# Asking for the weights of unit t + 5 ahead of the other loads of SyncE's slot t

### What is the reference?

```python
def reference(x, ...):
    x = first_block(x, ...)    # layer_ab, layer_c, rms_norm
    return second_block(x, ...)

def layer_ab(x, norm_g, w_in, ...):
    h = rms_norm(x, norm_g)
    g_q, g_k, g_v, g_lr, g_gate, f_q, f_k, f_v, f_f, f_gate = jnp.split(h @ w_in, split_idx, axis=-1)
    ...                        # gla_chunked, forgetting_attention, gates
    return x + jnp.concatenate([o_gla, o_fox], axis=-1) @ w_out

def layer_c(x, norm_g, w_in, ...):
    u, gate = jnp.split(rms_norm(x, norm_g) @ w_in, 2, axis=-1)
    z = jax.nn.gelu(s5_ssm(u, ...))
    z = z * jax.nn.sigmoid(z @ glu_w + glu_b)
    return x + (z * jax.nn.silu(gate)) @ w_out

def second_block(x, ...):
    for l in range(DEPTH):
        proj = jnp.einsum("bsd,de->bse", rmsnorm(x, norm_w[l]), w_in[l])
        ...                    # ssd_branch, conformer_branch, diff_attention_branch
        x = x + jnp.einsum("bse,ed->bsd", y, w_out[l])
    return x
```

### Which lines change?

In SyncE's loop the request for the weights of unit t + 5 is moved from the end of slot t to a place right behind the stores, ahead of the residual, the loads of inputs to convert and the steps of slot t. Nothing else differs.

```diff
             for t in range(NU):
                 if t - 1 in ENDS:
                     store_sp(e, ENDS[t - 1])
+                if t + 5 < NU:
+                    weights_sp(e, t + 5)
                 if UNITS[t][0] in XR_TURN and FIRST[UNITS[t][0]] == t:
                     residual_sp(e, UNITS[t][0])
                 for n in BY_SLOT.get(t + 1, ()):
                     convert_sp(e, n)
                 take(t)
-                if t + 5 < NU:
-                    weights_sp(e, t + 5)
             finish()
```

### What does the profiler show before the change?

How to read it: one execution, slowest core, us unless ns; L and a number is a source line. 1 busy time by engine, 2 the same in 40 slices (tenths; PEclk the granted TensorE clock), 3 DMA queues, 4 the chain that set the end, 5 groups by cost and what they waited for, 6 DMA issues and landing times.

```text
span 3824.2 us, 43173 instructions
## 1 busy us (share of the span) xinstructions
PE 3543.3 (93%) x16018; PEld 2823.8 (74%) x16018; DVE 2132.7 (56%) x3127; ACT 1292.2 (34%) x2014; POOL 153.2 (4%) x100
## 2 busy tenths in 40 slices
PE   7799998979889999999989999998899999999899
PEld 6677776767677788878878776686677877677667
DVE  6655545556565545534343675576665466566664
ACT  4233323334333223423243225424333223432432
POOL 2000000000002000000031000000002000000000
PEclk9899998989999999999999999999999999999899
DMA  4233334445565556645443433344346343334335
GB/s 152 94 113 117 106 125 134 155 162 174 185 233 191 175 180 186 204 161 202 167 160 111 145 133 119 110 132 169 110 145 237 112 150 130 108 122 155 125 131 190
DMA packets 286130, 574.59 MB, mean 150 GB/s; under 512 B 61393, under 2 KB 101089, under 8 KB 285409
## 3 DMA queue, kind: packets, MB, share of 16 engines
q1 hardware_dynamic: 285920, 571.83, 44.9%
HBM read 440.65 MB, written 131.07 MB: 149 GB/s over the span
## 4 chain that ended last, share of the span: by engine, by line
PE 47%; issue 22%; DVE 15%; ACT 7%; DMA 5%; DVEq 2%; POOLq 1%; SPq 1%; ACTq 0%
PE bank L541 31%; PE bank L540 9%; DVE weights_low L466 3%; ACT weights_high L393 2%; DMA arena<-in_s_bc 2%; DVE arena L1947 2%; ACT arena L1889 1%; PE bank L2224 1%; DMA arena<-fm_b 1%; POOLq L452 1%; PE bank L1064 1%; DVE arena L1811 1%; DVE act_low L524 1%; DVE arena L1942 1%; DMA convert_in<-x 1%
## 5 line engine op out<-in xcount | busy, mean ns | idle before, releaser
L541 PE MATMUL bank<-act_high,weights_high 128*128 128x512 f32 x3584 | 1456.3, 406 | 53.7 <-DVE stream_out L513 20.3
L541 PE MATMUL bank<-act_low,weights_high 128*128 128x512 f32 x3584 | 1421.2, 397 | 0.0
L466 DVE TENSOR_TENSOR weights_low<-weights_raw,weights_high 128x1024 fp32r<-128x1024 f32 x528 | 657.0, 1245 | 1287.3 <-ACT weights_high L393 1286.1
L393 ACT ACTIVATE weights_high<-weights_raw 128x1024 fp32r<-128x1024 f32 x528 | 558.0, 1057 | 1615.5 <-PE bank L541 1345.1
L541 PE MATMUL bank<-act_high,weights_low 128*128 128x512 f32 x3584 | 964.7, 390 | 0.0
L541 PEld LDWEIGHTS bank<-act_high,weights_high 128*128 128x128 f32 x3584 | 691.1, 193 | 220.7 <-DVE act_low L524 33.4
L541 PEld LDWEIGHTS bank<-act_low,weights_high 128*128 128x128 f32 x3584 | 689.9, 192 | 140.3 <-issue 3.6
L541 PEld LDWEIGHTS bank<-act_high,weights_low 128*128 128x128 f32 x3584 | 674.1, 188 | 140.5
L540 PE MATMUL bank<-weights_high,act_high 128*128 128x512 f32 x640 | 257.6, 402 | 23.1 <-DVE stream_out L479 18.0
L540 PE MATMUL bank<-weights_high,act_low 128*128 128x512 f32 x640 | 252.5, 394 | 0.0
L2021 DVE SCALAR_TENSOR_TENSOR residual_in<-residual_in,arena 128x512 f32<-128x512 f32 x240 | 180.3, 751 | 20.2 <-issue 1.2
(11 more groups left out here) (314 smaller groups left out, 2986.6 us busy)
## 6 DMA issues: line engine op xcount, KB each, us to landing
weights_raw<-in_w_all SPq DMA_DIRECT2D x528, 512.0 KB, 3.4
convert_in<-mix SPq DMA_DIRECT2D x80, 256.0 KB, 4.4
fm_b<-stream_out SPq DMA_DIRECT2D x72, 256.0 KB, 2.3
mix<-arena SPq DMA_DIRECT2D x64, 256.0 KB, 2.8
x_part<-stream_out SPq DMA_DIRECT2D x48, 256.0 KB, 2.3
residual_in<-x_part SPq DMA_DIRECT2D x12, 1024.0 KB, 6.5
x<-stream_out SPq DMA_DIRECT2D x48, 256.0 KB, 3.1
convert_in<-x SPq DMA_DIRECT2D x48, 256.0 KB, 5.0
```

What stands on the lines that cost most here:

```text
L393: e.activation(WH[:, t % 3, :], RAW[:, t % 3, :], ACT.Copy).then_inc(wh_ready, 1)
L466: e.tensor_tensor(WL[:, t % 3, :], RAW[:, t % 3, :], WH[:, t % 3, :].bitcast(F32), ALU.subtract).then_inc(wl_ready, 1)
L541: return e.matmul(bank[s][:, :], a[:, s * P:(s + 1) * P], h, start=start, stop=stop)
```

### How long did it take before?

| | |
|---|---|
| median of 3 runs (lowest to highest) | 3826.01 us (3822.46 to 3826.14) |
| profiled execution, time and span | 3826.01 us, 3824.2 us |
| granted TensorE clock, share of full speed | 0.97 |
| busy, share of the span: PE, PEld, DVE, ACT, POOL | 93%, 74%, 56%, 34%, 4% |
| loads of weights: count, size, median from issue to landing | 528, 512 KB, 3.4 us |
| chain that ended last: PE, issue, DVE, ACT, DMA | 47%, 22%, 15%, 7%, 5% |

### What did the forecast say?

The prediction took TensorE to bound the kernel. To 3826 us it added 16 and 6 us for the S5 table and 2 us for inputs to convert and S5 blocks with ten loads, 24 in all: 3850 us, from 3828 to 3882.

### What happened to the run time?

The edit cost 1.5% of the run time.

The kernel took 3879.85 us (3874.81 to 3889.24, 4 runs) where the kernel before took 3824.54 us: a ratio of 1.0148, 95% interval 1.0126 to 1.017. It is 55 us slower, where 24 us slower was forecast.

What follows compares the result with a forecast made beforehand.

Steps and rivals of the forecast that it cites:

- the weights are never late: ScalarE's split of the next weights waits 1345.1 us for TensorE, not for the transfer, so asking earlier removes nothing from TensorE's path.
- The S5 table: Load of in_s_bc, read by VectorE in the same unit: 1.2 us in 13 blocks gives 16 us, 2 us in 3 gives 6.
- the term for everything else, 2 us: Inputs to convert and S5 blocks with ten loads in a row: 2 us; most delayed loads have a unit or more.
- The way named in which it could end faster: Table not pushed back, request between a block's last store and next table gone: 16 blocks at 0.5 us, 3818 us; faster 0.08.

### Why the direction was right and the size too small

The main cause: four kinds of loads, the table of the S5 layer (256 KB), the small weights, the residuals and the inputs to convert, were put behind a request that waits for VectorE's split of weights in the same slot and then sends 512 KB of weights, one unit, ahead of them, while those of their readers that wait stand in the same slot or the next. Before, they stood behind the request of one unit earlier, whose wait ends one split earlier. With the four put ahead of the request again, and only the other steps left behind it, the kernel took 3813.4 us against 3821.9 us, so that in the whole the cost of 55 us was gone. In the profiles the units of weights beside which the S5 tables are made were then 15.0 us shorter than in the kernel before, and the rest of the kernel still 6.3 us longer.

- That the weights are never late, so that asking earlier gains nothing, was right. After the change ScalarE waits for TensorE ahead of its splits as it did before (1336.5 us, before 1345.1 us), and no wait for the weights' transfer is among the long ones (4.7 us, once).
- The S5 table, which VectorE reads in the slot of its load, was taken to cost 22 us, because it would be asked for up to 2.3 us later, behind the request, and read 1.2 us later in most blocks. Its units became 23.1 us longer, 17.0 us of it TensorE's wait for VectorE's products. Size and order of events were right: over the 16 blocks the load left on average 1.0 us behind the end of VectorE's split, before 1.3 us ahead of it, and was first used 5.8 us behind that end, before 4.6 us. What the account did not see is that the late start costs so much only with weights right in front, as there were before the change too. With the wait alone at the early place and the weights sent last, the load left 0.7 us behind the split's end, was first used 4.9 us behind it, and these units were only 3.5 us longer.
- The step that failed is the term for everything else, 2 us. It was argued that most of these loads have a unit or more until they are read. The profiles show 35 us outside the table's units. The small weights were overlooked: ScalarE reads them in the slot of their load, and its wait at the third layer's start rose from 2.02 to 7.79 us and held up the split of the large weights. Putting their load ahead took 11 us off a kernel that had the table ahead already. With residuals and inputs to convert alone ahead of the request the kernel took 43 us more than the kernel before, and not 55: another 12 us. VectorE's wait for one kind of residual rose from 2.4 to 11.4 us and ScalarE's for one kind of input from 9.7 to 30.0 us.
- Nor did the sum price what follows a wait of TensorE. Of the 58.3 us between the two profiled spans 35.7 us are longer waits of TensorE, and 22.7 us are the same 16018 matmuls taking longer. In one block of the table matmuls took 0.63 us each instead of 0.39 for some 3 us after a wait of 4.95 us, that is at the lower of the two clock levels (1.2 and 2.4 GHz); in the kernel before they did so for some 1.8 us after a wait of 3.61 us. Over the whole span the granted clock fell from 0.97 to 0.961. The slower matmuls are no fixed share of the waits: with the table alone put ahead of the request TensorE waited 271.5 us in all, 5.7 us less than in the kernel before, and its matmuls still took 15.8 us longer. What sets their share is not shown.
- The way named in which it could end faster, that the table is not pushed back and one request between a block's last store and the next table is gone, did not occur with the change, and could not: where the request of unit t + 4 stood before, that of unit t + 5 stands now. All 16 loads of the table left 0.4 us or more after VectorE's split. It occurred when the table alone was put ahead of the request: those units became 18 us shorter than in the kernel before, and the kernel took 3836.1 us against 3819.3 us.

The wait alone at the early place, with the weights still sent last, cost 27 us, the wait with the weights behind it and ahead of the loads 55 us. That the other 28 us come from loads that start late and then share the way with the weights is shown for the table's units, 3.5 us longer in the one case and 23.1 us in the other; for the other loads it is argued. No run sends these weights ahead of the loads without the wait.

The Trainium skill, DMA: Bandwidth & Descriptors, section "Anatomy of one DMA — SWDGE (gpsimd) path", says that a wait on a semaphore takes place on the issuing sequencer, ahead of the dispatch, and that the DMA engines only consume their queues. The trace agrees: SyncE sat 2591.1 us in the wait of this request (2047.3 before), and with the wait alone at the early place the last load of the table left 0.02 us after the split's end. The same page of the Trainium skill, section "Issuing engines are not separate DMA queues", says that DMAs run on the same 16 engines and interleave, whichever engine started them. That last load agrees with it: with the change, 0.4 us behind a request for weights, it took 3.66 us to its use, and 2.75 us with the wait alone, ahead of that request.

### What carries over to other kernels?

In a queue served in program order a request that waits is a gate for all that stands behind it: before moving one forward, list the loads behind it by the distance to their readers, and count those read in the same slot first. Here the request that nobody waited for, 512 KB read some three units later, belonged behind the four kinds of loads that somebody did wait for. Write the order of the queue out across the border of the loop: a request at the start of slot t is the neighbour of one at the end of slot t - 1, and only what stands between them tells the two apart. To price a new wait of TensorE, look for slower matmuls behind it too; here they were 22.7 us beside 35.7 us of waits, which is one pair of executions and no rate.

### What was not expected of the hardware?

A load issued 1.8 us earlier was read no earlier: in the last block of the S5 table the load of 256 KB, 0.5 us behind a request for 512 KB of weights, took 4.54 us from issue to use in the kernel before, and 2.75 us with the wait alone put early, where it left ahead of the weights; both were read some 2.75 us after the same split. And TensorE's busy time rose by 22.7 us with no matmul added, which is two fifths of the whole slowdown.
